# Out projection of the attention half as three fp32r products, value products split around it, and odd heads' probability copies on VectorE

**Profiler page.** How to read it: one execution, slowest core, us unless ns; L and a number is a source line. 1 busy time by engine, 2 the same in 40 slices (tenths; PEclk the granted TensorE clock), 3 DMA queues, 4 the chain that set the end, 5 groups by cost and what they waited for, 6 DMA issues and landing times.

```text
span 1447.6 us, 19218 instructions
## 1 busy us (share of the span) xinstructions
PE 1385.3 (96%) x7078; PEld 1112.9 (77%) x7078; DVE 979.7 (68%) x1554; ACT 612.6 (42%) x1229; POOL 322.1 (22%) x381
## 2 busy tenths in 40 slices
PE   7999999999989989988999999999998999999997
PEld 6887888887776446666778888888887888888886
DVE  5748789997997663234777777777776765556643
ACT  6444543316724567665522222222222646453211
POOL 3545456802630474443000000000000000000000
PEclk9999999999999999999999999999999999999999
DMA  6322233226223021122235444444567977662111
GB/s 212 81 55 82 66 98 109 93 82 218 88 88 145 30 73 59 60 73 74 73 132 174 167 152 152 155 159 162 174 204 247 333 223 233 227 220 87 58 58 44
DMA packets 137102, 189.01 MB, mean 131 GB/s; under 512 B 12720, under 2 KB 75568, under 8 KB 137008
## 3 DMA queue, kind: packets, MB, share of 16 engines
q1 hardware_dynamic: 120176, 152.17, 32.7%
q10 hardware_dynamic: 16832, 35.61, 6.4%
HBM read 130.08 MB, written 57.67 MB: 130 GB/s over the span
## 4 chain that ended last, share of the span: by engine, by line
PE 56%; DVE 3%; issue 3%; ACT 3%; DMA 1%; POOL 0%; SPq 0%; ACTq 0%; DVEq 0%; POOLq 0%
PE ps L707 15%; PE ps L709 15%; PE ps L708 15%; PE ps L976 3%; PE ps L909 2%; PE ps L923 2%; PE ps L901 2%; ACT pt L1415 1%; ACT ftr L1461 1%; PE ps L1164 0%; PE ps L986 0%; ACT lm L1406 0%; DVE tl L2167 0%; DMA rb<-in_w_ffn_down 0%; DVE wt L2322 0%
## 5 line engine op out<-in xcount | busy, mean ns | idle before, releaser
L2502 POOL TENSOR_TENSOR smf<-smf,sml 128x1 f32<-128x1 f32 x16 | 9.1, 581 | 742.4 <-DVE smf L2383 628.0
L707 PE MATMUL ps<-bh,ah 128*128 128x512 f32 x308 | 120.1, 390 | 3.8 <-DVE u2b L2234 3.8
L708 PE MATMUL ps<-bl,ah 128*128 128x512 f32 x308 | 119.8, 389 | 0.0
L709 PE MATMUL ps<-bh,al 128*128 128x512 f32 x308 | 119.8, 389 | 0.0
L707 PE MATMUL ps<-wbh,xth 128*128 128x512 f32 (+1 forms) x320 | 119.0, 372 | 0.0
L708 PE MATMUL ps<-wbl,xth 128*128 128x512 f32 (+1 forms) x320 | 118.0, 369 | 0.0
L709 PE MATMUL ps<-wbh,xtl 128*128 128x512 f32 (+1 forms) x320 | 117.8, 368 | 0.0
L2330 DVE TENSOR_TENSOR al<-ra,ah 128x512 fp32r<-128x512 f32 x77 | 53.1, 690 | 73.8 <-ACT ah L1626 73.6
L707 PE MATMUL ps<-th,ssh 128*128 128x512 f32 x240 | 93.6, 390 | 1.8 <-DVE u2b L2210 1.2
L708 PE MATMUL ps<-tl,ssh 128*128 128x512 f32 x240 | 93.4, 389 | 0.0
L709 PE MATMUL ps<-th,ssl 128*128 128x512 f32 x240 | 93.4, 389 | 0.0
(11 more groups left out here) (347 smaller groups left out, 3788.7 us busy)
## 6 DMA issues: line engine op xcount, KB each, us to landing
raw<-in_w_in SPq DMA_DIRECT2D x49, 256.0 KB, 3.1
wt<-in_w_ffn_down SPq DMA_DIRECT2D x44, 256.0 KB, 7.1
down_sums<-wt ACTq DMA_DIRECT2D x44, 256.0 KB, 5.1
ra<-hidden_sums SPq DMA_DIRECT2D x44, 256.0 KB, 3.0
rb<-down_sums SPq DMA_DIRECT2D x44, 256.0 KB, 3.8
raws<-in_w_ffn_gate SPq DMA_DIRECT2D x21, 512.0 KB, 4.0
raws<-in_w_ffn_up SPq DMA_DIRECT2D x21, 512.0 KB, 5.4
ret_rows<-stg SPq DMA_DIRECT2D x32, 320.0 KB, 3.5
```

The costliest lines, as they stand in the source:

```text
L707: pe.matmul(o, ah, wh, start=start, stop=False, skip_group_check=resumes)
L708: pe.matmul(o, ah, wl, start=False, stop=False, skip_group_check=resumes)
L709: return pe.matmul(o, al, wh, start=False, stop=stop, skip_group_check=resumes)
```

**Timings so far.**

| what | value |
|---|---|
| median of 3 runs | 1453.06 us (1447.74 to 1455.93) |
| profiled execution, its own time | 1449.32 us |
| its span in the trace | 1447.6 us |
| TensorE busy over the span | 1385.3 us (96%) |
| VectorE busy | 979.7 us (68%) |
| ScalarE busy | 612.6 us (42%) |
| GpSimd busy | 322.1 us (22%) |
| chain that ended last | TensorE 56% of the span, VectorE 3%, ScalarE 3%, DMA 1% |
| attention steps in the trace | about 458 to 680 us |
| TensorE / ScalarE / VectorE busy in 580 to 610 us | 27.65 / 20.70 / 9.39 us of 30 |

**Computes.**

```python
q_lat = jnp.einsum('bshd,hdc->bshc', aq, w_uk[i]) * (DSA_HEAD_DIM ** -0.5)
...
o_lat = dsa_sparse_attention(q_lat, c_kv, qi, ki, wi)      # softmax over selected keys
y_dsa = jnp.einsum('bshc,hcd->bshd', o_lat, w_uv[i]).reshape(B, S, DSA_WIDTH)

mix = jnp.concatenate([y_ret, y_dsa], axis=-1) @ w_out[i]
x = x + rms_norm(mix, post_mix_g[i])
f = rms_norm(x, pre_ffn_g[i])
```

**Patch.** From block b1 on the projection takes each operand apart into an fp32r high part and a low part and makes three fp32r products. ScalarE makes the high parts (four weight tiles, once, in steps 13 to 17, and each half block of values), VectorE the low parts. The value products of the step with the projection are made in two parts, the first five eighths before the projection and the rest behind it; in a step with row transposes half of them are made behind these. The logits that followed the projection directly now come in their usual place two steps on. From b4 on VectorE makes the probability copies of odd heads. Three small tiles move, the steps of `block_values` and `head_keys` shift, and `rows_lo` comes one step later.

```diff
+    YDL = sb("ydl", [P, NP, P], 134, F32R)
+    YDH = [sb(f"ydh{i}", [P, 2, P], 6 + i, F32R) for i in range(2)]
+    WDL = sb("wdl", [P, NP, D], 92, F32R)
+    WDH = [sb(f"wdh{k}", [P, D], a, F32R) for k, a in enumerate((88, 140, 200.5, 108))]
...
-    VALUES_AT = {0: 0, 5: 1, 9: 2, 11: 3, 14: 4, 17: 5, 19: 6, 22: 7}
-    KEYS_AT_STEP = {7: 0, 10: 1, 13: 2, 15: 3}
+    VALUES_AT = {0: 0, 3: 1, 9: 2, 13: 3, 17: 4, 19: 5, 21: 6, 23: 7}
+    KEYS_AT_STEP = {5: 0, 7: 1, 10: 2, 15: 3}
+    WD_HI_AT = {13: 0, 14: 1, 15: 2, 17: 3}
+    def by_vector(t):
+        return t % 2 == 1 and t // H >= NP
...
# TensorE
-        def prob_values(m):
+        def prob_values(m, js, ends):
...
+            if not js.start:
+                values_ready(m)
+            for j in js:
...
         def out_projection(b, dh):
...
-                pe.wait_ge(s["v_ms"], 2 * (b + 1))
                 if b == 0:
+                    pe.wait_ge(s["v_ms"], 2)
                     pe.wait_ge(s["load_wo"], 32)
+                else:
+                    pe.wait_ge(s["v_yl"], 2 + 2 * b)
+                if b == 1:
+                    pe.wait_ge(s["v_wol"], 2 * NP)
             for k in range(NP):
-                m = pe.matmul(pair(2)[:, ds], YDT[:, k, :], WO[:, k, ds], start=(k == 0), stop=(k == NP - 1))
+                if b == 0:
+                    m = pe.matmul(pair(2)[:, ds], YDT[:, k, :], WO[:, k, ds], start=(k == 0), stop=(k == NP - 1))
+                else:
+                    m = mm3(pair(2)[:, ds], YDH[k // 2][:, k % 2, :], YDL[:, k, :], WDH[k][:, ds], WDL[:, k, ds],
+                            k == 0, k == NP - 1)
...
         for t in range(STEPS + TAIL):
-            if t < STEPS and t % 2 == 0 and at_block(t - 2, OUT_LAG) is None:
+            if t < STEPS and t % 2 == 0:
                 pair_logits(t // 2)
...
+            rest = None
             if t % 2 == 0 and 4 <= t <= STEPS + 2:
-                prob_values((t - 4) // 2)
+                pv = (t - 4) // 2
+                n = pv // NP + 1
+                cut = (5 * n + 7) // 8 if at_block(t, OUT_LAG) is not None else (n + 1) // 2 if at_late(t, FT_LAG) is not None else n
+                prob_values(pv, range(0, cut), cut == n)
+                rest = range(cut, n) if cut < n else None
...
                 out_projection(at_block(t, OUT_LAG), 1)
-                if t + 2 < STEPS:
-                    pair_logits(t // 2 + 1)
...
+            if rest is not None:
+                prob_values(pv, rest, True)
...
# ScalarE
+        def down_weights_hi(k):
+            if k == 0:
+                act.wait_ge(s["load_wo"], 32)
+            sc.copy(WDH[k][:, :], WO[:, k, :]).then_inc(s["a_whi"], 1)
+        def values_hi(g):
+            act.wait_ge(s["v_ms"], g + 1)
+            sc.copy(YDH[g % 2][:, :, :], YDT[:, 2 * (g % 2):2 * (g % 2) + 2, :]).then_inc(s["a_yrh"], 1)
...
-            if 2 <= t <= STEPS + 1:
+            if 2 <= t <= STEPS + 1 and not by_vector(t - 2):
                 read_probs(t - 2)
...
+            if at_half(t, 4) is not None and at_half(t, 4) >= 2:
+                values_hi(at_half(t, 4))
+            if t in WD_HI_AT:
+                down_weights_hi(WD_HI_AT[t])
...
# VectorE
+        def copy_probs(t):
+            keys = (t // H + 1) * P
+            dve.wait_ge(s["t_tp"], tp_at[("tr", t)] + 1)
+            dve.wait_ge(s["t_pv"], pairs_done(t - 3))
+            v.tensor_copy(PT[t % 3][:, 0:keys], pair(2, keys)).then_inc(s["a_tp"], 1)
+        def down_weights_lo(k):
...
+            v.tensor_tensor(WDL[:, k, :], WO[:, k, :], WDH[k][:, :].bitcast(F32), ALU.subtract).then_inc(s["v_wol"], 1)
+        def values_lo(g):
+            dve.wait_ge(s["a_yrh"], NP - 1 + g - 1)
+            ks = slice(2 * (g % 2), 2 * (g % 2) + 2)
+            v.tensor_tensor(YDL[:, ks, :], YDT[:, ks, :], YDH[g % 2][:, :, :].bitcast(F32), ALU.subtract)\
+             .then_inc(s["v_yl"], 1)
...
             if at_half(t, 4) is not None:
                 scale_values(at_half(t, 4))
+            if at_half(t, 5) is not None and at_half(t, 5) >= 2:
+                values_lo(at_half(t, 5))
+            if t - 1 in WD_HI_AT:
+                down_weights_lo(WD_HI_AT[t - 1])
...
-            if STEPS - H <= t < STEPS:
-                rows_lo(0, t - (STEPS - H))
+            if STEPS - H < t <= STEPS:
+                rows_lo(0, t - 1 - (STEPS - H))
...
+            if t % 2 == 1 and t >= 2 and t - 2 < STEPS and by_vector(t - 2):
+                copy_probs(t - 2)
```

More of the change, by code:

```diff
@@ L102, in build @@
     SCL = sb("scl", [P, RT, 2 * H], 7.5)
-    CAND = sb("cand", [P, RT - B0], 7.34375, I32)
-    FLIP = sb("flip", [P, RT - B0], 7.375, I32)
-    CNT = sb("cnt", [P, RT - B0], 7.40625)
+    CAND = sb("cand", [P, RT - B0], 1.625, I32)
+    FLIP = sb("flip", [P, RT - B0], 1.65625, I32)
+    CNT = sb("cnt", [P, RT - B0], 1.6875)
     POSI = sb("posi", [P, RT], 7.3125, I32)
@@ L910, in prob_transposes, with values_ready @@
             m.then_inc(s["t_tp"], 1)
-        def prob_values(m):
+        def prob_values(m, js, ends):
             b, i = divmod(m, NP)
+            g = m // 2
+            if not js.start:
+                values_ready(m)
+            for j in js:
+                for half, t in enumerate((2 * m, 2 * m + 1)):
+                    ins = pe.matmul(bank(6 + g % 2)[HALF[half], m % 2 * P:(m % 2 + 1) * P], VT[j][:, t % H * HD:(t % H + 1) * HD],
+                                    PT[t % 3][:, j * P:(j + 1) * P], start=(j == 0), stop=(j == b))
+            if ends and m % 2 == 1:
+                pe.wait_ge(s["a_bs"], g + 1)
+                for i in range(2):
+                    ins = pe.transpose(bank(6 + g % 2)[:, (2 + i) * P:(3 + i) * P], YDT[:, 2 * (g % 2) + i, :], ID)
+            if ends:
+                ins.then_inc(s["t_pv"], 1)
+        def values_ready(m):
+            b, i = divmod(m, NP)
+            g = m // 2
             pe.wait_ge(s["a_tp"], tp_at[("tr", 2 * m + 1)] + 1)
-            g = m // 2
             if i == 0 and b < NP:
@@ L920, in prob_values @@
                 pe.wait_ge(s["v_ms"], g - 1)
[L921 to L929, removed]
         def pair_outputs_transposes(hp):
@@ L2080, in scale_values @@
              .then_inc(s["v_ms"], 1)
+        def down_weights_lo(k):
+            dve.wait_ge(s["a_whi"], LAST + NP + k + 1)
+            if k == 0:
+                dve.wait_ge(s["t_tp"], tp_at[("mx", 0)] + 1)
+            v.tensor_tensor(WDL[:, k, :], WO[:, k, :], WDH[k][:, :].bitcast(F32), ALU.subtract).then_inc(s["v_wol"], 1)
[4 more added lines that the diff above has]
+             .then_inc(s["v_yl"], 1)
         def scale_mix(b):
```

**After the run.** Change in run time: -0.54%.

The changed kernel takes 1445.09 us (median of 4 runs, 1443.79 to 1446.16) against 1452.69 us for the kernel before (4 runs, 1447.74 to 1455.93): ratio 0.9946, 95% interval 0.9927 to 0.9965. That is 7.6 us by the medians, under half of the 16.4 us forecast and just inside the stated range (1427 to 1446 us). The profiled execution took 1443.79 us.

A forecast was written before the change was run, and what follows sets the result against it. TensorE's own program was taken to set the pace in the attention steps, broken by short waits for a shared PSUM pair. Terms: -11.4 (projection) - 7 (waits) + 2 (new waits) = -16.4 us, so 1436.7 us, range 1427 to 1446 us.

The forecast's parts named there:

- the term for new waits in b1 to b3: In b1 to b3, where search pieces stand in VectorE's queue, 2 us of new waits were expected, as a cost.
- VectorE has idle time: Attention steps: VectorE was said to have idle time for its copies; a low part should take about 0.42 us.
- The faster projection: Projections from b1 on: three fp32r products replace fp32, 5.5 us instead of 7.13 per block, 11.4 us gained over seven blocks.
- The reordered waits: TensorE's attention-step waits for ScalarE's probability copies (11.6 us) and transposed-row copy (6.6 us): about 7 of 18.2 us regained.
- The feared side: Low parts late in every block, seven projections each waiting 3 us or more: about 1463 us; slower by over 0.5%: 0.05.

**Why the prediction was right in its gains and wrong in its cost.**

**Main cause of the shortfall: four instructions on VectorE.** The kernel became 7.6 us faster (1452.69 to 1445.09 us), not 16.4. With the four low parts of the weights left out of VectorE's queue, and as many products on TensorE, it took 1437.22 us, 0.9895 of the time before instead of 0.9946. They cost 7 to 8 us. They stand in the steps just ahead of b1's projection, between the masked logits of b1 and b2, where VectorE was already making the masks for later blocks; the logits, and with them TensorE, waited 3.22 us at once, and the projection behind that wait began at the lower clock. That the kernel without them comes within 0.6 us of the forecast's 1436.7 us is in part luck: 5.0 us of waits for low parts of the values stood in it, and the projection gained less than forecast.

**The step that failed** is the term for new waits in b1 to b3, put at 2 us. It priced a low part of the values at 0.42 us and never priced those of the weights: 1.2 us each alone, 5.7 us in all as measured. In place of the 2 us, TensorE waited 3.22 us for masked logits ahead of b1's projection and 2.25 us for a low part of the values ahead of b2's, and both projections began at the lower clock. "VectorE has idle time" was read from b5, where masked logits of 768 keys stood behind long idle stretches; in the steps of b1 to b3 of the kernel before (475 to 500 and 500 to 525 us) VectorE was busy 13.63 and 19.32 us of 25. The low parts of the values were mis-sized as well, 930 ns in the mean instead of 420, because some took up to 2.2 us: those that met GpSimd's work.

**The faster projection: right, smaller than forecast, and mostly given back.** Forecast was 1.6 us per block, 11.4 us in all. At the higher clock it saves 7.06 - 5.71 = 1.35 us, from start to next start; the forecast set 7.13 us, which includes the end of the last product, against spacings of starts. In the profiled execution four of seven blocks saved this, and b1, b2 and b7, each behind a wait of 2.25 to 3.22 us, took 7.1 to 7.2 us. Where VectorE had room the three products paid: from b3's projection to b7's it took 111.2 us, and 115.8 us with the plain fp32 projection in the otherwise changed kernel. That kernel as a whole took 1446.57 us, so the three-product part is worth about 1.6 us net, which the scatter doesn't tell from nothing.

**The reordered waits: right.** Forecast was 7 us; the changed kernel with the plain projection is 6.2 us faster than the old one by its ratio, and TensorE's waits in its attention steps sum to 18.2 us against 25.3. Putting value products whole ahead of the projection and logits behind it again gave 1450.06 us, 5 us slower than the changed kernel, so the order carries most of it. The share of VectorE's copies isn't settled: with all copies on ScalarE it took 1447.26 us, 2 us more, and the intervals of the two ratios overlap.

**The feared side**, low parts late ahead of every projection, came true for two of seven: 2.25 us at b2 and 2.74 us at b7, where two weight parts of the FFN (2.35 us) stand ahead of the last low part in VectorE's queue. Taking these waits away brought nothing: without any low parts the kernel took 1439.31 us, no better than without those of the weights alone. TensorE then waited 2.92 us, not 1.57, for a probability copy held up in ScalarE's queue behind an addition on GpSimd, and the clock was lower in the mean, 0.991 to 0.994 against 0.995 to 0.996; which of the two took the gain isn't settled.

**What stays open** is how the 7 to 8 us divide. One part is the clock's. The same wait of 2.74 us ahead of b7's projection was followed by products 0.43 us apart in the changed kernel and 0.23 us without the low parts of the weights, 1.5 us of difference per projection. The mean granted clock of all four executions was 0.990 to 0.992 and 0.995 to 0.996 in these two kernels. The gap of about 0.004 is some 6 us of 1440 at full speed, an estimate and an upper bound, since a low clock costs nothing while TensorE waits. Up to the end of b1's projection, the profiled executions differ by 6.4 us: 3.6 us by waits and 2.8 us by the spacing of products. Another part is time lost beside GpSimd: with no low parts at all, TensorE still waited 1.92 us for masked logits ahead of b1's projection, behind a search piece that took 2.59 us beside GpSimd, as in the changed kernel, instead of 0.56 us.

**What to carry to other kernels.**

Price every instruction that a change puts on a helper engine, by the stretch in which it runs: VectorE, busy 9.39 us of 30 in b5, was busy 19.32 us of 25 in 500 to 525 us. Each engine works in the order of its program, so what TensorE waits for stands behind what it doesn't need yet. One-time preparation, such as splitting weights, would belong in a stretch where that engine has room; that was not tried here. A wait taken away pays at most up to the next one in the same chain.

**What the runs showed of the hardware that was not expected.**

Some VectorE instructions whose operands all lie in SBUF were held up while GpSimd worked. From GpSimd's timeline of the kernel after:

```profile
496.19 2.94 POOL L2706 TENSOR_TENSOR fn<-xr,gpf 128x1024 f32<-128x1024 f32 x1
...
519.83 2.36 POOL L2702 TENSOR_TENSOR xr<-xr,mxa 128x1024 f32<-128x1024 f32 x1
```

and from VectorE's:

```profile
520.63 1.85 DVE L2138 TENSOR_TENSOR ydl<-ydt,ydh 128x256 fp32r<-128x256 f32 x1
```

The low part that takes 0.42 us at its shortest takes 1.85 us here and ends at 522.48 us, 0.3 us after GpSimd's instruction (522.19). The search piece's 128x768 scalar instruction, 0.56 us in the kernel before, took 2.59 us beside GpSimd's (496.19 to 499.13 us) and ended at 499.55 us. Masked logits of 128x384, which read PSUM and SBUF, kept their 0.55 us throughout. GpSimd can be the one that pays: its product of 128x1024 took 3.32 us beside a low part of the weights, which kept its 1.22 us, and 2.35 us in the kernel before.

The Trainium skill's page "SBUF — State Buffer" (section "Who interferes with whom") says that VectorE and GpSimd share a port pair under an exclusive lock, and that a VectorE instruction with two SBUF inputs contends with a GpSimd one that reads SBUF. The trace agrees: 1.85 us against 0.42 us, ending 0.3 us behind GpSimd's instruction.

How much of the 7 to 8 us is this standstill can be estimated for the stretch ahead of b1's projection, from one execution of each kernel. In the changed kernel it added 0.9 us to a low part of the weights and 2.0 us to the search piece. Without the low parts of the weights it added 2.1 us to a low part of the values. So by this estimate the standstills make some 0.8 us of the 3.6 us by which the logits of b2 ahead of that projection came later; the rest is the low parts' own time in VectorE's queue.
